# Weights of one projection loaded and used ahead of x tiles, results stored from the residual's buffer, and the last root on ScalarE

## The chip, the cores and the metric

The kernel runs on the 8 cores of one Trainium2 chip. Every core works on its own 2048 of the 16384 tokens, with 128 more on each side, and the cores exchange nothing. The metric is device time in microseconds (us) of the slowest core, the median of several runs.

## The reference

One layer of a hybrid encoder. What is computed, cut to what matters here:

```python
h = rmsnorm(x, pre_norm_g)
q, k, v, g_a, u_p, g_p = split(h @ w_in)          # 512, 128, 128, 512, 512, 512 columns
a = banded_attention(q, k, v, rel_bias, sink) * silu(g_a)     # |i-j| <= 128, 8 heads, 2 kv heads
p = multiscale_pool(u_p, pool_w, pool_scale) * silu(g_p)      # centred means over 2/4/8/16 minus the token
x = x + rmsnorm(concat([a, p]) @ w_out, post_norm_g)
```

x is (1, 16384, 1024) in float32, w_in is 1024 x 2304, w_out 1024 x 1024.

## The kernel before

A core holds 18 tiles of x, e = 0 to 17, of 128 tokens each, in four segments of four tiles (s = 0 to 3). The query blocks b = 0 to 15 and the result tiles t = 0 to 15 are tiles e = 1 to 16. Five engines run their own instruction streams and meet at semaphores. All streams are made from one list of words, ORDER_TEXT: each engine walks the list and issues its share of each word. The word `q.1.0` for instance is 8 matmuls on TensorE and a copy on ScalarE. So the list fixes the order on each engine, and a wait holds up all that stands behind it on that engine.

**The words that the text uses.** `xq.e` is the sum of squares of x tile e (ScalarE, line 709), `xr.e` its inverse root (GpSimd, lines 937 and 939, a power of -0.5), `xs.e` the scaling to bf16 (VectorE for e under 10, line 794), `xt.e` eight transposes on TensorE (line 543) and the copy into hT (VectorE, line 801). `cast.j` turns half-megabyte piece j of w_in into bf16 with the gain of the norm on it (ScalarE line 722, GpSimd line 933): pieces 0 and 1 are for k and v, 2 to 5 for q, 6 to 9 for u, 10 to 13 for g_a, 14 to 17 for g_p. `kt.e`, `k`, `v`, `q.s.c`, `u.s.c`, `ga.s.c`, `gp.s.c` are projections (8 matmuls of 512 columns per chunk c, line 600); `uh` is u for the 16 tokens at the segment's left edge (line 611); `qj.j` is the projection to q of segment 0 by one piece of weights, all four chunks at once (line 588). `qk.b.c` is the score matmul of a pair of heads (line 630), with the bias and the maximum on VectorE (line 844) and the exponential on ScalarE (line 772). The probabilities are then turned, by TensorE and VectorE (`pt`, lines 640 and 851) or by a DMA (`dt`, line 493); `pv` multiplies by v (line 653), `on` normalises, `ot` turns. `wa` and `yt` are the window sums of the pool group, on GpSimd and VectorE. `oh.t.half` is the output projection (line 688, `oi` its first half apart) with the square on ScalarE (line 778); `sr.t` the inverse root of the result's mean square (GpSimd, lines 943 and 945); `of.t` scales the result into `os_` (VectorE, line 909); `rs.t` adds x (GpSimd, line 1040); `st.t` stores. `warm` is a row of matmuls of the identity, 128 columns each, which nobody reads (line 604).

**Loads.** SyncE issues nearly all DMAs, in the order of its own stream. First comes the list FRONT: `early.j` is w_in piece j into a buffer that is free at the start, `slot.i` the i-th load of a ring of six 512 KB slots (x tiles 0 to 9 in this kernel), `bias.h` the relative bias of head h, read back from a table that ScalarE has written to DRAM (word `scr`; 192 KB each). After FRONT the ring is refilled: load i+6 is issued when the reader of load i is done. VectorE waits for bias 0, 4, 1, 5 at the first `qk` and for bias 2, 6, 3, 7 at the third.

**The end of a tile.** `of.t` writes `os_[:, t % 2]`, `rs.t` adds x from its ring slot in place in `os_`, `st.t` stores from `os_`. `of.t` waits for the store of tile t-2:

```python
if t >= 2:
    dve.wait_ge(sig[f"os{t % 2}"], 16 * (t // 2))
```

The ring slot is free once `rs.t` has run, so SyncE issues the next load of that slot ahead of the store. For tile 15 VectorE does the last multiply and add in one instruction per half (line 861), and for tile 14 it adds x to the second half (line 866).

Of the kernel before, what the change touches and what calls it, by code (L numbers as in the profile page):

```python
# [70 lines left out]
qk.0.1 xt.5 pt.0.0 xs.6 pt.0.1 q.0.2 xq.7 q.0.3 xq.8 xr.6 xr.7
qk.0.2 xr.8 xs.7 xq.9 k.1 v.1 xt.6 xs.8 xr.9
qk.0.3 xt.7 xt.8 cast.6 cast.7 cast.8 cast.9 pt.0.2 xs.9 pv.0.0
qk.1.0 pv.0.1 q.1.0 edge q.1.1 q.1.2 uh cast.10
qk.1.1 u.0.0 pv.0.2 wa.0.0.0 pt.0.3
qk.1.2 u.0.1 wout.0 yt.0.0 u.0.2 q.1.3 cast.11 wa.0.1.0 cast.12 wa.0.1.1 xt.9 cast.13 pt.1.0 wout.1
qk.1.3 u.0.3 yt.0.1 pt.1.1 cast.14 cast.15 pv.0.3 k.2 cast.16 wa.0.2.0 wa.0.2.1 on.0 ga.0.0 wa.0.2.2
qk.2.0 ga.0.1 pt.1.2 cast.17 gate.ga.0.0 gate.ga.0.1 yt.0.2 gate.ga.0.2 wout.2 wout.3 ga.0.2 ga.0.3 wa.0.3.0 wa.0.3.1 wa.0.3.2 pv.1.0
qk.2.1 gate.ga.0.3 ot.0 gp.0.0
qk.2.2 pv.1.1 pt.1.3 pt.2.0 gp.0.1 gate.gp.0.0 pv.1.2 pt.2.1  # L80
qk.2.3 u.1.0 wa.0.3.3 gate.gp.0.1 pv.1.3 yt.0.3 on.1 v.2 dt.3.0 dt.3.1 pt.2.2
qk.3.0 pp.0.0 pp.0.1 yt.1.0 u.1.1 wout.4 post.0.0 uc.1 gp.0.2 pv.2.0 pv.2.1
qk.3.1 pt.2.3 gate.gp.0.2 gate.gp.0.3 wa.1.0.0 wout.5 wout.6 post.0.1 wa.1.1.0 wa.1.1.1 gp.0.3 ga.1.0
qk.3.2 ga.1.1 pv.2.2 pv.2.3 u.1.2 on.2 ot.1 gate.ga.1.0 yt.1.1 u.1.3 wa.1.2.0 wa.1.2.1 wa.1.2.2 post.0.2 xq.10
qk.3.3 ot.2 post.0.3 xq.11 xq.12 xr.10 dt.3.2 pp.0.2 pv.3.0 dt.3.3 dt.4.0 yt.1.2 pp.0.3 ga.1.2 ga.1.3 post.1.0 gate.ga.1.1
# [1025 lines left out]
```

## Time and profile before

| what | us |
|---|---|
| median of 3 runs (lowest, highest) | 279.34 (278.86, 279.73) |
| the profiled execution's own time | 278.8 |
| its span, slowest core (core 6) | 277.7 |
| spans of the eight cores | 270.8 to 277.7 |
| TensorE / VectorE / ScalarE / GpSimd busy in the span | 247.9 / 181.3 / 177.6 / 147.1 |
| mean granted TensorE clock of core 6 | 0.990 |

The profile is of one execution on the slowest core, and all times in it count from the span's start. Around the span lie 1.1 us that the device time has on top. An engine's busy time is the union of its instructions; a row of several merged instructions gives the start, the length from the first start to the last end, and the count.

### The profile page before, as it was taken

The numbers are of one execution on the slowest core, as the hardware profiler recorded it, in microseconds if no ns is written. First come the engines' busy times: TensorE is split into PE (matmuls) and PEld (weight loads), VectorE is DVE, ScalarE is ACT, GpSimd is POOL, SyncE is SP. The second block draws the span as 40 slices with busy tenths as digits, with TensorE's granted clock in tenths as the row PEclk, the third lists the DMA queues.
The fourth block names the chain that finished last, engine by engine and source line by source line (L and its number), as shares of the span: only waits on it lengthen the run. The fifth ranks groups of instructions, "written<-read, shape, count | busy, mean of one in ns | idle before, by whom it ended". The sixth has DMA issues, their size and how long they took to land.

```text
span 277.7 us, 7500 instructions; the slowest of 8 cores (270.8 to 277.7 us)
## 1 busy us (share of the span) xinstructions
PE 247.9 (89%) x2010; PEld 146.0 (53%) x2010; DVE 181.3 (65%) x454; ACT 177.6 (64%) x458; POOL 147.1 (53%) x200
## 2 busy tenths in 40 slices
...
GB/s 123 310 335 283 253 234 361 297 193 165 286 318 146 44 157 169 110 234 136 356 112 75 165 79 233 110 54 260 110 337 222 77 67 201 209 115 228 113 146 158
DMA packets 55271, 52.63 MB, mean 190 GB/s; under 512 B 40448, under 2 KB 43168, under 8 KB 55232
## 3 DMA queue, kind: packets, MB, share of 16 engines
...
## 4 chain that ended last, share of the span: by engine, by line
PE 68%; DMA 15%; SPq 5%; issue 3%; POOL 2%; DVE 2%; ACT 1%; ACTq 1%; DVEq 0%; POOLq 0%
PE ring L600 31%; PE ring L688 19%; PE sS L630 6%; DMA sb_PT<-sb_P 5%; DMA sb_B<-tab_scr 4%; PE ob L653 4%; DMA y<-sb_os 3%; DMA sb_upT<-onehot 3%; SPq L456 3%; PE ring L640 2%; PE ring L543 1%; PE ring L576 1%; PE ring L566 1%; SPq L444 1%; PE ring L661 1%
## 5 line engine op out<-in xcount | busy, mean ns | idle before, releaser
L600 PE MATMUL ring<-sb_hT,sb_Win_b 128*128 128x512 bf16 (+4 forms) x608 | 111.7, 335 | 2.2 <-DVE sb_os L909 2.2
L772 ACT ACTIVATE sb_P<-sb_sc,sb_nm 128x385 bf16<-128x385 f32 x128 | 77.9, 610 | 42.5 <-DVE sb_nm L844 36.3
L844 DVE CUSTOM_DVE_ANT_0 sb_sc<-sS,sb_B 128x385 f32<-128x385 f32 x128 | 66.4, 555 | 32.0 <-PE sS L630 21.7
L600 PEld LDWEIGHTS ring<-sb_hT,sb_Win_b 128*128 128x128 bf16 x608 | 54.0, 98 | 48.0 <-issue 3.2
L688 PE MATMUL ring<-sb_Wout_b,sb_G 128*128 128x512 bf16 x256 | 60.0, 379 | 0.0
L688 PEld LDWEIGHTS ring<-sb_Wout_b,sb_G 128*128 128x128 bf16 x256 | 24.2, 98 | 25.8 <-issue 0.4
L630 PE MATMUL sS<-sb_kz,sb_qT 128*128 128x384 bf16 x128 | 32.5, 330 | 4.5 <-DVE sb_nm L844 4.2
L1040 POOL TENSOR_TENSOR sb_os<-sb_os,sb_slots 128x1024 f32<-128x1024 f32 (+1 forms) x15 | 34.1, 2288 | 3.6 <-DVE sb_os L909 3.6
L943 POOL TENSOR_SCALAR sb_r<-sb_ms 128x1 f32<-128x1 f32 x16 | 5.3, 331 | 50.5 <-ACT sb_junk L778 49.9
L1007 POOL TENSOR_TENSOR sb_ta<-sb_upT 128x527 f32<-128x527 f32 x16 | 17.0, 1065 | 16.4 <-ACT sb_upT L759 11.1
L751 ACT ACTIVATE sb_tt<-ring 128x512 f32<-128x512 f32 x32 | 18.6, 588 | 10.7 <-PE ring L600 8.3
L778 ACT ACTIVATE sb_junk<-ring 128x512 bf16<-128x512 f32 x32 | 18.8, 586 | 9.8 <-PE ring L688 9.2
L909 DVE SCALAR_TENSOR_TENSOR sb_os<-ring,sb_rstd,sb_gpost 128x512 f32<-128x512 f32 x30 | 21.1, 745 | 5.0 <-DMA y<-sb_os 3.5
L772 ACT ACTIVATION_READ_ACCUMULATOR sb_P<-sb_sc,sb_nm 128x1 f32 x128 | 23.9, 187 | 0.0
L820 DVE SCALAR_TENSOR_TENSOR sb_G<-sb_tt,ring 128x512 bf16<-128x512 f32 x32 | 21.5, 680 | 3.6 <-ACT sb_tt L751 3.6
L709 ACT ACTIVATE sb_junk<-sb_slots 128x1024 bf16<-128x1024 f32 x18 | 18.9, 1051 | 5.3 <-DMA sb_slots<-x_ext 5.1
L653 PEld LDWEIGHTS ob<-sb_v,sb_PT 128*128 128x128 bf16 x384 | 17.6, 99 | 7.8 <-issue 1.3
L653 PE MATMUL ob<-sb_v,sb_PT 128*128 128x64 bf16 x384 | 19.4, 195 | 0.9 <-DMA sb_PT<-sb_P 0.9
L801 DVE COPY sb_hT<-ring 128x1024 bf16<-128x1024 bf16 x18 | 12.2, 686 | 8.2 <-PE ring L543 8.2
L630 PEld LDWEIGHTS sS<-sb_kz,sb_qT 128*128 128x128 bf16 x128 | 10.8, 98 | 12.6 <-issue 6.5
L543 PE MATMUL ring<-sb_ident,sb_xb 128*128 128x128 bf16 x144 | 12.7, 242 | 4.7 <-DVE sb_xb L794 4.7
L877 DVE TENSOR_TENSOR sb_onorm<-ob,sb_rden 128x512 bf16<-128x512 f32 x16 | 11.1, 692 | 7.6 <-PE ob L653 5.1
...
## 6 DMA issues: line engine op xcount, KB each, us to landing
sb_slots<-x_ext SPq DMA_DIRECT2D x34, 512.0 KB, 6.5
y<-sb_os SPq DMA_DIRECT2D x14, 512.0 KB, 5.4
sb_slots<-w_in SPq DMA_DIRECT2D x8, 512.0 KB, 8.9
sb_slots<-w_out SPq DMA_DIRECT2D x8, 512.0 KB, 9.9
sb_Wout_b<-w_in SPq DMA_DIRECT2D x4, 512.0 KB, 16.2
sb_G<-w_in SPq DMA_DIRECT2D x4, 512.0 KB, 13.1
...
sb_os<-w_in SPq DMA_DIRECT2D x2, 512.0 KB, 7.8
```

The source lines that it names most:

```text
L600: m = pe.matmul(bank(tok)[:, off:off + m_], lhsT=Win_b[:, dk, wcol:wcol + 128], rhs=hT[:, dk, col:col + m_], start=(dk == 0), stop=(dk == 7))
L630: m = pe.matmul(sS[:, g, 1 - g:385 - g], lhsT=qT[s % 2][:, c, (b % 4) * 128:(b % 4 + 1) * 128], rhs=kz[:, g, b * 128:b * 128 + 384], start ...
L653: m = pe.matmul(ob[:, h * 64:(h + 1) * 64], lhsT=PT[:, (n - 1) % NPT, 3 * g + j, :], rhs=v[:, (b + j) % RING_V, 64 * g:64 * g + 64], start ...
L688: m = pe.matmul(bank(tok), lhsT=lhs, rhs=Wout_b[:, ek, half * 512:(half + 1) * 512], start=(ek == 4), stop=(ek == 3))
L709: act.activation(out=junk[:], in_=slot(("xs", e)), func=AF.Square, scale=1.0 / 32.0, accum_out=ms[:, e:e + 1]).then_inc(sig["act_sq"], 1)
L751: act.activation(out=tt[:, (n - 1) % 2, :], in_=bank(tok), func=AF.Tanh, scale=0.5).then_inc(sig["act_tanh"], 1)
L772: act.activation(out=P[:, (n - 1) % 3, 31 + 385 * g:416 + 385 * g], in_=sc[:, g, :], func=AF.Exp, bias=nm[:, g:g + 1], scale=-1.0, accum_o ...
L778: act.activation(out=junk[:, 0:512], in_=bank(tok), func=AF.Square, scale=1.0 / 32.0, accum_out=ms2[:, t, half:half + 1]).then_inc(sig["ac ...
L820: dve.scalar_tensor_tensor(out=G[s % 2][:, c + (4 if which == "gp" else 0), :], in0=tt[:, (n - 1) % 2, :], scalar=1.0, in1=bank(tok[1:]), ...
L844: dve.tensor_tensor_reduce(out=sc[:, g, :], in0=sS[:, g, 0:385], in1=B[:, 4 * g + c, ::-1], scale=-1.0, scalar=3e38, op0=ALU.add, op1=ALU. ...
L909: dve.scalar_tensor_tensor(out=os_[:, t % 2, cols], in0=bank(("oh", t, half)), scalar=rstd2[:, t:t + 1], in1=gpost[:, cols], op0=ALU.mult, ...
L1040: pool.tensor_tensor(out=os_[:, t % 2, 0:n], in0=os_[:, t % 2, 0:n], in1=slot(tok)[:, 0:n], op=ALU.add).then_inc(sig["pool_res"], 1)
```

## The change

1. **Order of the first loads.** In FRONT w_in pieces 5 to 8 (6 to 8 are for u) now stand ahead of all the biases, piece 9 among them, and x tiles 7 and 8 behind all of them. Slot 9 of the ring now holds w_in piece 10, and x tile 9 comes after it.
2. **u of segment 0 chunk by chunk.** A new word `uj.j` (j = 0 to 3) multiplies by w_in piece 6 + j as soon as it is cast, into four PSUM banks, as `qj` does for q. `u.0.c` is then only ScalarE's copy.
3. **Stores from the residual's slot.** `rs.t` writes its sum into the ring slot that held x, and the store reads from there. `of.t` waits for `rs` of tile t-2 and no longer for its store. The slot is free only when the store has landed: a new word `ld.t` makes SyncE wait for that and then load.
4. **Last tile.** The root of tile 15 is taken on ScalarE (Sqrt, with a Sqrt on a dummy operand right after the last exponential) and VectorE's reciprocal. GpSimd adds x to both halves of tile 14, and VectorE's add there is gone.
5. **36 more warm matmuls**, in three words of 12, around `uh` and `v.1`.
6. ORDER_TEXT is written anew from first to last word. The counts of the other instructions stay.

```diff
 FRONT_TEXT = """
-early.0 slot.0 early.1 slot.1 slot.2 slot.3 slot.4 slot.5 early.2 early.3 early.4 bias.0 slot.6 early.5 bias.4 bias.1 bias.5 slot.7 slot.8 bias.2
-    bias.6 bias.3 bias.7 slot.9 early.6 early.7 early.8 poolw.0 early.9
+early.0 slot.0 slot.1 slot.2 slot.3 early.1 slot.4 slot.5 early.2 early.3 early.4 slot.6 early.5 early.6 early.7 early.8 bias.0 bias.4 bias.1 bias.5
+    bias.2 early.9 bias.6 bias.3 bias.7 slot.7 poolw.0 slot.8 slot.9
 """
...
             if tok[0] == "st":
-                i = LOAD_NO["rs", tok[1]]
-                if i + NSLOT < len(LOADS):
-                    for name, n in slot_freed(LOADS[i]):
-                        sp.wait_ge(sig[name], n)
-                    load(i + NSLOT)
                 store(tok[1])
+            elif tok[0] == "ld":
+                t = tok[1]
+                sp.wait_ge(sig[f"os{t % 2}"], 16 * (t // 2 + 1))
+                load(LOAD_NO["rs", t] + NSLOT)
...
+            elif kind == "uj":
+                j = tok[1]
+                wait_job(6 + j)
+                if j == 0:
+                    pe.wait_ge(sig["dve_hT"], 6)
+                    for c in range(4):
+                        wait_bank(("u", 0, c))
+                for c in range(4):
+                    for dk in (2 * j, 2 * j + 1):
+                        m = pe.matmul(bank(("u", 0, c)), lhsT=Win_b[:, dk, 1280 + c * 128:1408 + c * 128], rhs=hT[:, dk, 136:648], start=(dk == 0), stop=(dk == 7))
+                    if j == 3:
+                        m.then_inc(sig["pe_group"], 1)
...
+                if tok == ("qk", 15, 3):
+                    act.activation(out=std15[:], in_=rstd[:, 0:1], func=AF.Sqrt).then_inc(sig["act_root"], 1)
...
+                if tok == ("oh", 15, 1):
+                    act.wait_ge(sig["act_sqo"], 32)
+                    act.wait_ge(sig["dve_s15"], 1)
+                    act.wait_ge(sig["act_root"], 1)
+                    act.activation(out=std15[:], in_=ms2[:, 15, 1:2], func=AF.Sqrt, bias=s15[:], scale=1.0).then_inc(sig["act_root"], 1)
...
                 landed(dve, tok)
+                dve.wait_ge(sig["act_root"], 2)
+                dve.reciprocal(out=rstd2[:, t:t + 1], in_=std15[:]).then_inc(sig["dve_root"], 1)
+                dve.wait_ge(sig["dve_root"], 1)
...
                         dve.wait_ge(sig["act_sqo"], 2 * t + half + 1)
+                        if half == 0:
+                            dve.tensor_scalar(out=s15[:], in0=ms2[:, t, 0:1], scalar1=EPS, scalar2=None, op0=ALU.add).then_inc(sig["dve_s15"], 1)
...
                 if t >= 2:
-                    dve.wait_ge(sig[f"os{t % 2}"], 16 * (t // 2))
+                    dve.wait_ge(sig["pool_res"], t - 1)
...
-                pool.tensor_tensor(out=os_[:, t % 2, 0:n], in0=os_[:, t % 2, 0:n], in1=slot(tok)[:, 0:n], op=ALU.add).then_inc(sig["pool_res"], 1)
+                pool.wait_ge(sig["dve_out"], 2 * t + 2)
+                pool.tensor_tensor(out=slot(tok), in0=os_[:, t % 2, :], in1=slot(tok), op=ALU.add).then_inc(sig["pool_res"], 1)
```

**The first loads on SyncE.** Before, from w_in piece 2 on (`sb_Wout_b` and `sb_G` are only the places where pieces 2 to 9 wait, `sb_B` is the bias, `sb_slots<-x_ext` an x tile, `sb_ta` the pool weights):

```order
L435 DMA sb_Wout_b<-w_in 128x2x512 x3
L456 DMA sb_B<-tab_scr 128x1x384 [waits scr]
L444 DMA sb_slots<-x_ext 128x1024 [waits dve_xb]
L435 DMA sb_Wout_b<-w_in 128x2x512
L456 DMA sb_B<-tab_scr 128x1x384 [waits scr] x3
L444 DMA sb_slots<-x_ext 128x1024 [waits dve_xb] x2
L456 DMA sb_B<-tab_scr 128x1x384 [waits scr] x4
L444 DMA sb_slots<-x_ext 128x1024 [waits dve_xb]
L435 DMA sb_G<-w_in 128x2x512 x3
L486 DMA sb_ta<-pool_w 128x4x128
L435 DMA sb_G<-w_in 128x2x512
```

and now:

```order
L443 DMA sb_Wout_b<-w_in 128x2x512 x3
L452 DMA sb_slots<-x_ext 128x1024 [waits dve_xb]
L443 DMA sb_Wout_b<-w_in 128x2x512
L443 DMA sb_G<-w_in 128x2x512 x3
L464 DMA sb_B<-tab_scr 128x1x384 [waits scr] x5
L443 DMA sb_G<-w_in 128x2x512
L464 DMA sb_B<-tab_scr 128x1x384 [waits scr] x3
L452 DMA sb_slots<-x_ext 128x1024 [waits dve_xb]
L495 DMA sb_ta<-pool_w 128x4x128
L452 DMA sb_slots<-x_ext 128x1024 [waits dve_xb]
L443 DMA sb_slots<-w_in 128x2x512 [waits dve_xb]
L452 DMA sb_slots<-x_ext 128x1024 [waits dve_xb]
```

Three pieces of u's weights moved ahead of all the biases, and the x tiles 7, 8 and 9 behind them.

**The same stretch on TensorE.** Before, from `v.1` to the first dense projections (`sS` are scores, `ob` the attention output; the x24 row is `q.1.0` to `q.1.2`, which need x tile 8):

```order
L576 MATMUL ring<-sb_Win_b,sb_hT 128x128 x16
L543 MATMUL ring<-sb_ident,sb_xb 128x128 x8
L630 MATMUL sS<-sb_kz,sb_qT 128x384
L633 MATMUL sS<-sb_mneg,sb_ones 128x128
L630 MATMUL sS<-sb_kz,sb_qT 128x384
L633 MATMUL sS<-sb_mneg,sb_ones 128x128
L543 MATMUL ring<-sb_ident,sb_xb 128x128 x16
L640 MATMUL ring<-sb_ident,sb_P 128x128 x6
L653 MATMUL ob<-sb_v,sb_PT 128x64 x6
L630 MATMUL sS<-sb_kz,sb_qT 128x384 x2
L653 MATMUL ob<-sb_v,sb_PT 128x64 x6
L600 MATMUL ring<-sb_hT,sb_Win_b 128x512 x24
```

and now, from the last two pieces of u (`uj.2`, `uj.3`, the x16 row) to `uh`, the turned probabilities and `v.1`:

```order
L608 MATMUL ring<-sb_hT,sb_Win_b 128x512 x16
L650 MATMUL sS<-sb_kz,sb_qT 128x384
L653 MATMUL sS<-sb_mneg,sb_ones 128x128
L650 MATMUL sS<-sb_kz,sb_qT 128x384
L653 MATMUL sS<-sb_mneg,sb_ones 128x128
L624 MATMUL ob<-sb_ident 128x128 x12
L631 MATMUL ring<-sb_hT,sb_Win_b 128x16 x32
L660 MATMUL ring<-sb_ident,sb_P 128x128 x6
L551 MATMUL ring<-sb_ident,sb_xb 128x128 x8
L660 MATMUL ring<-sb_ident,sb_P 128x128 x12
L584 MATMUL ring<-sb_Win_b,sb_hT 128x128 x16
L624 MATMUL ob<-sb_ident 128x128 x24
```

u's 32 matmuls of 512 columns and `uh`'s 32 of 16 columns moved ahead of `q.1.0`. Behind these rows come `qk.0.3`, `xt.7`, `xt.8` and then `q.1.0`.

**SyncE in the middle of the program**, at the first stores. Before (`y<-sb_os` is a store, `DMA_TRANSPOSE` a `dt`, `pool_res` counts the `rs`):

```order
L452 DMA sb_slots<-x_ext 128x1024 [waits pool_res]
L472 DMA y<-sb_os 128x1024 [waits pool_res]
L444 DMA sb_slots<-x_ext 128x1024 [waits pool_res]
L472 DMA y<-sb_os 128x1024 [waits pool_res]
L493 DMA_TRANSPOSE sb_PT<-sb_P 128x6x128 [waits act_exp,pe_group] x4
L444 DMA sb_slots<-x_ext 128x1024 [waits pool_res]
L472 DMA y<-sb_os 128x1024 [waits pool_res]
L493 DMA_TRANSPOSE sb_PT<-sb_P 128x6x128 [waits act_exp,pe_group] x6
```

and now (`os0` and `os1` count landed stores):

```order
L470 DMA y<-sb_slots 128x1024 [waits pool_res]
L502 DMA_TRANSPOSE sb_PT<-sb_P 128x6x128 [waits act_exp,pe_group] x3
L460 DMA sb_slots<-x_ext 128x1024 [waits os0]
L452 DMA sb_slots<-x_ext 128x1024 [waits os1]
L470 DMA y<-sb_slots 128x1024 [waits pool_res]
L502 DMA_TRANSPOSE sb_PT<-sb_P 128x6x128 [waits act_exp,pe_group] x4
L470 DMA y<-sb_slots 128x1024 [waits pool_res]
L452 DMA sb_slots<-x_ext 128x1024 [waits os0]
L460 DMA sb_slots<-x_ext 128x1024 [waits os1]
L502 DMA_TRANSPOSE sb_PT<-sb_P 128x6x128 [waits act_exp,pe_group] x6
```

The loads that stood ahead of the stores and waited for GpSimd's add now stand behind them and wait for the store's landing; the second store of these rows (tile 3) is followed by two such loads at once.

## Rows read from the trace of the kernel before

**Rows 1.** The page's busy time by engine, and the chain that ended last, by engine

```profile
PE 247.9 (89%) x2010; PEld 146.0 (53%) x2010; DVE 181.3 (65%) x454; ACT 177.6 (64%) x458; POOL 147.1 (53%) x200
...
PE 68%; DMA 15%; SPq 5%; issue 3%; POOL 2%; DVE 2%; ACT 1%; ACTq 1%; DVEq 0%; POOLq 0%
```

**Rows 2.** One 10 us stretch: busy of PE, PEld, DVE, ACT, POOL; granted clock, DMA share, GB/s

```profile
40.00:50.00 10.00, 6.91 (x74) 5.37 (x73) 6.70 (x16) 7.55 (x21) 4.39 (x9) 0.83 1.05 330
```

**Rows 3.** Waits from 50 us on for TensorE; one of ScalarE's (total, times, longest)

```profile
PE ring L600 <- DVE sb_os L909: 2.2, 1, 2.2
PE sS L630 <- DVE sb_nm L844: 1.2, 2, 0.9
PE ob L653 <- DMA sb_PT<-sb_P: 0.9, 1, 0.9
...
ACT sb_P L772 <- DMA sb_PT<-sb_P: 5.4, 2, 3.3
```

**Rows 4.** Timeline: first readers of loads that they had waited for

```profile
21.94 0.72 ACT L722 ACTIVATE sb_Win_b<-sb_Wout_b,sb_gpre 128x512 bf16<-128x512 f32 x1 [1.05 <-DMA sb_Wout_b<-w_in]
...
30.81 0.69 POOL L933 TENSOR_SCALAR sb_Win_b<-sb_Wout_b,sb_gpre 128x512 bf16<-128x512 f32 x1 [3.61 <-DMA sb_Wout_b<-w_in]
...
35.08 0.56 DVE L844 CUSTOM_DVE_ANT_0 sb_sc<-sS,sb_B 128x385 f32<-128x385 f32 x1 [1.56 <-DMA sb_B<-tab_scr]
...
43.41 0.56 DVE L844 CUSTOM_DVE_ANT_0 sb_sc<-sS,sb_B 128x385 f32<-128x385 f32 x1 [3.30 <-DMA sb_B<-tab_scr]
...
51.24 0.69 POOL L933 TENSOR_SCALAR sb_Win_b<-sb_G,sb_gpre 128x512 bf16<-128x512 f32 x1 [1.70 <-DMA sb_G<-w_in]
```

**Rows 5.** DMA issues of the whole span: count, KB each, median us to landing

```profile
y<-sb_os SPq DMA_DIRECT2D x14, 512.0 KB, 5.4
...
tab_scr<-sb_upT ACTq DMA_DIRECT2D x1, 256.0 KB, 7.5
```

**Rows 6.** Timeline of TensorE: q of segment 0, q of segment 1, uh

```profile
26.99 7.07 PE L588 MATMUL ring<-sb_hT,sb_Win_b 128*128 128x512 bf16 x32
...
49.39 5.65 PE L600 MATMUL ring<-sb_hT,sb_Win_b 128*128 128x512 bf16 x24
54.87 0.95 PE L611 MATMUL ring<-sb_hT,sb_Win_b 128*128 128x16 bf16 x32
```

**Rows 7.** The chain that ended last: start, us, what

```profile
56.16 1.73 PE ring L600 x8
...
63.90 0.45 PE ring L543 x8
...
129.62 8.52 DMA y<-sb_os
```

**Rows 8.** Timeline: one x tile's square, root, scaling and copy, near 40 us

```profile
40.53 1.05 ACT L709 ACTIVATE sb_junk<-sb_slots 128x1024 bf16<-128x1024 f32 x1
...
42.20 0.57 POOL L939 TENSOR_TENSOR sb_rstd<-sb_r,sb_nhalf 128x1 f32<-128x1 f32 x1
...
44.38 0.75 DVE L794 TENSOR_SCALAR sb_xb<-sb_slots,sb_rstd 128x1024 bf16<-128x1024 f32 x1
...
45.04 0.68 DVE L801 COPY sb_hT<-ring 128x1024 bf16<-128x1024 bf16 x1
```

**Rows 9.** Timeline: table load at the start, tile 14's first square, the last tile

```profile
3.74 1.28 ACT L701 ACT_TABLE_LOAD   x1 [3.74 <-issue]
...
265.90 0.60 ACT L778 ACTIVATE sb_junk<-ring 128x512 bf16<-128x512 f32 x1 [0.95 <-PE ring L688]
...
272.05 0.60 ACT L778 ACTIVATE sb_junk<-ring 128x512 bf16<-128x512 f32 x1 [0.18 <-PE ring L688]
...
272.84 0.70 DVE L901 TENSOR_TENSOR ring<-ring,sb_gpost 128x512 f32<-128x512 f32 x1 [0.16 <-ACT sb_junk L778]
...
273.36 0.56 POOL L945 TENSOR_TENSOR sb_rstd<-sb_r,sb_nhalf 128x1 f32<-128x1 f32 x1
...
274.09 1.41 DVE L861 SCALAR_TENSOR_TENSOR sb_os<-ring,sb_rstd,sb_slots 128x512 f32<-128x512 f32 x2
```

More of the change, by code:

```diff
@@ L70 @@
 qk.0.0
[L71 to L85, printed above, removed]
```

199 lines of the change are left out of this document (111 added, 88 removed).

## The prediction

> **What bounds the kernel now.** I read the page's busy times and the chain first: TensorE is busy for 247.9 of 277.7 us and carries 68% of the chain, no other engine over 66% of the span [rows 1]. So the time is TensorE's work plus its idle time, and an edit is worth what it takes from that idle time. Then the waits and the stretches, to see where the idle time lies. From 50 us on TensorE waits 2.2 + 1.2 + 0.9 = 4.3 us in all [rows 3]. Nearly all the rest lies ahead of 49.4 us, where the dense projections begin with q of segment 1 [rows 6]; from 40 to 50 us TensorE is busy for 6.91 of 10 us at a granted clock of 0.83 while the DMA share is 1.05 [rows 2]. The front is bound by loads. The end is a short serial tail of 5.6 us after the last matmuls begin to drain, at 272.05, to 277.7 [rows 9].
>
> What gates the front: VectorE stood 1.56 us for the first four biases, until 35.1, and 3.30 us for the last four, until 43.4 [rows 4]. These come in SyncE's order, so a load's arrival can be counted from what stands ahead of it. Between 43.4 and 51.2 five and a half half-megabyte loads arrived (x tile 9, w_in pieces 6 to 9, the 256 KB of pool_w): 7.8 us, 1.42 us each. Between 35.1 and 43.4 two x tiles and four biases: 8.3 - 2.8 = 5.5 us, so 1.37 us for a bias of 192 KB, nearly as much as for 512 KB. From 30.8 to 35.1 it was three biases, 1.43 us each.
>
> **Term 1, the front.** Now the same DMAs stand in another order, and I count again. Piece 5 of w_in arrived at 30.8 with one bias ahead of it [rows 4]; that bias is behind it now, so 29.4. The table write of ScalarE only changes place in that sum: it comes after the fifth square now, at about 20 us instead of 12.5, takes some 7.5 us [rows 5], and the biases, which SyncE can then issue from about 27.5 us, still have loads ahead of them in flight. Pieces 6, 7, 8: +4.3, 33.7. Four biases: +5.5, 39.2 for the first scores' bias (35.1 before). Four more and piece 9: +6.9, 46.1 (43.4 before). Then x tile 7 (47.5), pool_w (48.2), x tile 8 at 49.6, piece 10 (51.0), x tile 9 at 52.4. The check: by then all that had arrived at 51.2 before is there and piece 10 on top, 51.2 + 1.4 = 52.6.
>
> x tile 8 is what q of segment 1 needs. After it lands: square and read-out 1.2 us, root on GpSimd 1.0 (0.57 and a shorter one ahead of it, with their hand-over), scaling 0.75, then on VectorE the two score instructions of `qk.0.3` (2 x 0.56) and the copies of tiles 7 and 8 (2 x 0.68) [rows 4, 8]. 49.6 + 1.2 + 1.0 + 0.75 + 1.1 + 1.4 = 55.1 us for `q.1.0`, against 49.4, 5.7 us later. On ScalarE the square of tile 9 now stands ahead of the copy of `v.1`, whose bank `q.1.0` takes, and of the exponentials of `qk.0.3`. Tile 9 is there at 52.4, its square ends at 53.6, the copy at 54.0: 1.1 us short of becoming the gate.
>
> What TensorE has done by then that it had not before: 32 matmuls of 512 columns for u at 1.73 us per 8 [rows 7], 6.9 us, and `uh`, 0.95 us of which 0.8 are its own [rows 6]: 7.7 us. There is room for it: in the 9 us from the last bias to `q.1.0` TensorE has some 5 us to do. The 36 warm matmuls cost 2.0 us at 8 x 128 columns in 0.45 us [rows 7], up to twice that at the lower clock; the wait for x tile 8 covers them, and without it they would be 2.0 us on the path. **Front: 5.7 - 7.7 = -2.0 us.** Bounds: if x tile 8 comes so early that `q.1.0` starts at 49.4 as before, -7.7. If each load of the front takes 0.3 us more than counted, `q.1.0` is at about 59 and the front costs 2. I take the count, since its two checks agree to 0.2 us.
>
> **Term 2, the stores.** The 2.2 us are one place: `of.2` on VectorE waits for the store of tile 0, in flight for 8.52 us from 129.62, and a projection of segment 2 waits for the bank that `of.2` frees [rows 3, 7]. Now `of.2` waits for GpSimd's add of tile 0, over when that store is issued. **-2.2 us**, bounds -2.2 and 0 (another wait ends last there: the root of tile 2, behind two adds on GpSimd). The wait has not gone, though. It sits on SyncE, ten times, in front of the load of the slot; behind it in SyncE's stream stand DMA transposes, and for these ScalarE's next exponential and `pv` wait. A store lands in 5.4 us in the median [rows 5]. The transposes are issued about four pairs ahead of their use, so I take nothing for it; the rival below is this.
>
> **Term 3, the tail.** Before, VectorE's second product with the gain ended at 273.54 and GpSimd's root at 273.92, and the last two instructions began at 274.09 [rows 9]. Now the two products start about 0.1 us later, behind a one-column add, and end at about 273.6; ScalarE's root needs some 0.3 us after 272.74 and is ready; then comes a reciprocal of one column and the hand-over to the next instruction, 0.2 + 0.2: 274.0. **-0.1 us.** The table of the root has to be loaded after the last exponential. A table load took 1.28 us [rows 9]; with the dummy root 1.5, and ScalarE had 0.95 us idle there, so tile 14's squares come up to 0.6 us late, six microseconds ahead of the last one. I take 0, bounds 0 and +0.6. The Trainium skill (ScalarE: Activation LUTs, What ACT_TABLE_LOAD costs) counts 2.66 us for a switch with its drain; by it the squares would be 1.9 us late, still inside the six, and the sum stays.
>
> **Sum.** -2.0 - 2.2 - 0.1 = -4.3 us on the profiled execution's 278.8, so 274.5. That execution lies 0.5 us under the median of 279.34, which gives **275.0 us**. Other waits in the middle (1.2 and 0.9 us) may move by as much either way, since the whole order is new; I leave them at their sum.
>
> **The rivals.**
> - *The load order is no gate.* Tiles 7 and 8 arrive soon enough that `q.1.0` starts at about 49.4 again, and all of the 7.7 us is gained: 279.3 - 7.7 - 2.2 - 0.1 = 269.3. For it: TensorE waited for biases, not x tiles. Against: both tiles now stand behind all biases, and the DMA share leaves no gap.
> - *The front gives nothing.* `q.1.0` at 57.1, by later x tiles, by tile 9's square ahead of `v.1` (it decides from a landing at 53.5 on), or by the lower clock after the sparse stretch (24 matmuls took 5.65 us instead of 3 x 1.73 = 5.2 [rows 6, 7]): 277.0.
> - *The change does not do what it says.* Nothing in the front, and another wait in place of the store's: 279.3.
> - *Slower: SyncE stands behind landing stores.* Ten loads wait for a landing, one right behind its own store (tile 3). A late transpose made ScalarE wait for up to 3.3 us and TensorE for 0.9 [rows 3]. At 0.9 us in each of the ten places: 275.0 + 9.0 = 284.0. It decides from 0.5 us per place on: ten of these outweigh the 4.3 us and 0.8 more. Against it: in the kernel before the same stream held loads and stores between transposes, with only two such waits.
> - *A second table load*, between the last square and the root, if the root's table has no square. Then 1.28 us lie on the path [rows 9], less the 0.5 that ScalarE has to spare: 275.8. The Trainium skill says in the same page (Table sets: the hidden batching unit) that exponential and root are in different sets and that a switch is due each time; with its 2.66 us it would be 277.2. Only one load was seen for exponential, tanh, square and copy together.
>
> **Chances.** The forecast 0.38 (its own range 273 to 277), with a second table load 0.05, all gained 0.14, front nothing 0.20, no effect 0.09, slower 0.14. The range runs from 270.5 to 279.8: it leaves out the best case's end and the slower rival. A measurement of this kernel tells a difference from 0.3% on, 0.8 us. Faster 0.38 + 0.05 + 0.14 + 0.20 = 0.77, same 0.09, slower 0.14.
>
> **What would show it.** In the changed profile: the first scores' bias near 39 us and the last near 46; u's 32 matmuls and `uh` ahead of `q.1.0`, and this near 55 with TensorE idle or warming for several us ahead of it; no wait of line 934 (`of`) for a store; on SyncE waits for stores of some microseconds, and ScalarE's waits for DMA transposes about as long as before (5.4 us); one more table load near 265 us and none after it; the last two VectorE instructions 0.1 us closer to the last square. I am wrong in the front if `q.1.0` starts before 52 or after 57, and in the middle if TensorE's waits behind it sum to over 4 us or under 1.

## The result, and the profile after

| | median us (lowest, highest) | to the kernel before, 95% interval |
|---|---|---|
| before | 279.53 (278.86, 280.56) | 1 |
| changed kernel | 276.01 (275.94, 277.47) | 0.9883 [0.9838, 0.9928] |
| changed kernel, measured anew beside e10 to e12 | 276.88 (276.05, 280.09) | 0.9951 [0.9912, 0.9990] |

The kernel became faster, by 0.5 to 1.2%. The forecast of 275.0 us lay 1.0 us below the first measurement and 1.9 us below the second. The second lies beside the 277.0 us of the rival "the front gives nothing", and the front, counted at -2.0 us, did give nothing. So it is in part luck that the time fell into the forecast's own range. Single executions of every kernel, in which the cores of one die show a lower granted clock and take several per cent longer, are left out of all ratios and means here. The span of the slowest core went from 277.7 to 274.9 us, and that core is number 4 now, no longer number 6.

Page of the changed kernel, busy times and chain, for [rows 1]:

```profile
PE 249.5 (91%) x2046; PEld 148.5 (54%) x2046; DVE 184.3 (67%) x455; ACT 179.5 (65%) x461; POOL 147.1 (54%) x199
...
PE 75%; DMA 15%; SPq 4%; issue 2%; ACT 1%; DVE 1%; ACTq 0%; DVEq 0%
```

TensorE's share of the chain rose from 68% to 75%. Its stretches on core 4, for [rows 2] (us, busy time with the count, granted clock, DMA share, GB/s):

```profile
40.00:50.00 10.00, 8.52 (x100) 1.00 0.97 293
50.00:60.00 10.00, 8.45 (x103) 1.00 0.59 183
60.00:70.00 10.00, 10.00 (x78) 1.00 0.83 220
70.00:100.00 30.00, 27.91 (x235) 1.00 0.78 229
```

From 40 to 50 us TensorE does more than before, at full clock. What is new is idle time behind it, 1.55 us from 50 to 60 and 2.1 us from 70 to 100, where the kernel before had next to none. The waits of TensorE from 50 us on, core 4, for [rows 3] (us in total, times, longest):

```profile
PE ring L681 <- ACT sb_upT L779: 1.7, 1, 1.7
PE ring L660 <- ACT sb_P L792: 1.2, 1, 1.2
PE ring L620 <- DVE sb_hT L828: 0.7, 1, 0.7
PE ring L551 <- DVE sb_xb L821: 0.4, 1, 0.4
PE ring L620 <- DVE sb_G L907: 0.4, 1, 0.4
PE ob L673 <- DMA sb_PT<-sb_P: 0.3, 1, 0.3
```

The wait for `sb_os` is gone. Behind `q.1.0` the waits of this core sum to 2.6 us (1.7 + 0.4 + 0.3 and one of 0.2), inside the 1 to 4 us that the prediction allowed. The 1.7 us are new: a turning of `on` needs the bank that ScalarE's copy of `u.1.0` frees. That copy stands behind the square of x tile 11, which waited for its load. ScalarE at that place:

```profile
89.27 1.06 ACT L729 ACTIVATE sb_junk<-sb_slots 128x1024 bf16<-128x1024 f32 x1 [3.95 <-DMA sb_slots<-x_ext]
90.33 0.57 ACT L779 COPY sb_upT<-ring 128x512 f32<-128x512 f32 x1
```

The front of core 4, for [rows 4, 6]: GpSimd, ScalarE, VectorE and TensorE, each in order of time (start, length, then in brackets the idle time ahead and what ended it):

```profile
48.65 0.62 POOL L1004 CAST sb_poolw_b<-sb_ta 128x512 bf16<-128x512 f32 x1 [2.66 <-DMA sb_ta<-pool_w]
49.49 0.23 POOL L962 TENSOR_SCALAR sb_r<-sb_ms 128x1 f32<-128x1 f32 x1 [0.23 <-POOL sb_poolw_b L1004]
50.41 1.07 POOL L1032 TENSOR_TENSOR sb_ta<-sb_upT 128x527 f32<-128x527 f32 x1
52.25 0.57 POOL L964 TENSOR_TENSOR sb_rstd<-sb_r,sb_nhalf 128x1 f32<-128x1 f32 x1
...
47.85 1.06 ACT L729 ACTIVATE sb_junk<-sb_slots 128x1024 bf16<-128x1024 f32 x1 [0.83 <-DMA sb_slots<-x_ext]
50.10 1.04 ACT L729 ACTIVATE sb_junk<-sb_slots 128x1024 bf16<-128x1024 f32 x1
53.28 1.06 ACT L729 ACTIVATE sb_junk<-sb_slots 128x1024 bf16<-128x1024 f32 x1 [2.05 <-DMA sb_slots<-x_ext]
...
41.20 0.56 DVE L871 CUSTOM_DVE_ANT_0 sb_sc<-sS,sb_B 128x385 f32<-128x385 f32 x1 [3.37 <-PE sS L653]
52.88 0.67 DVE L858 SCALAR_TENSOR_TENSOR sb_yT<-sb_ta,sb_upT 128x512 bf16<-128x512 f32 x1
53.47 0.74 DVE L821 TENSOR_SCALAR sb_xb<-sb_slots,sb_rstd 128x1024 bf16<-128x1024 f32 x1
55.09 1.28 DVE L828 COPY sb_hT<-ring 128x1024 bf16<-128x1024 bf16 x2
...
56.62 1.89 PE L620 MATMUL ring<-sb_hT,sb_Win_b 128*128 128x512 bf16 x8 [0.70 <-DVE sb_hT L828]
```

The last row is `q.1.0`. The squares are those of x tiles 7, 8 and 9. The loads came nearly as counted on this core: tile 7 at 47.85 (47.5 forecast), pool_w at 48.65 (48.2), tile 9 at 53.28 (52.4), tile 8 by 50.10 (49.6). The cores differ by more than that: pool_w lands between 45.96 and 49.91 and tile 9 between 50.16 and 53.84, in the mean 0.5 and 0.4 us sooner than counted, and on core 6, from whose rows the count was made, 1.7 and 1.4 us later. The first scores, at 41.20, waited for TensorE and not for a bias (39.2 forecast), and those of the third pair for no bias either. SyncE's part, for [rows 5] (KB each, median us to landing):

```profile
y<-sb_slots SPq DMA_DIRECT2D x14, 512.0 KB, 3.4
sb_B<-tab_scr SPq DMA_DIRECT2D x8, 192.0 KB, 6.7
tab_scr<-sb_upT ACTq DMA_DIRECT2D x1, 256.0 KB, 10.1
```

The table write took 10.1 us and not 7.5. VectorE waited for no bias, but that does not show that the write cost nothing: SyncE stood behind it until 29.0 us, so that x tile 7 was issued only at 37.53, and the chain that ended last leads through both (start, us, what):

```profile
18.84 10.10 DMA tab_scr<-sb_upT
...
37.53 10.18 DMA sb_slots<-x_ext
```

From 30 to 45 us the DMA share was 0.94 on this core and 0.99 to 1.03 on the other seven, where it was 1.02 to 1.05 on all cores before. So the load queue ran nearly full, and what the wait cost stays open.

The tail of core 4, for [rows 9], first ScalarE, then VectorE:

```profile
262.25 1.28 ACT L795 ACT_TABLE_LOAD   x1
263.54 0.20 ACT L795 ACTIVATE sb_std<-sb_rstd 128x1 f32<-128x1 f32 x1
263.65 0.58 ACT L800 ACTIVATE sb_junk<-ring 128x512 bf16<-128x512 f32 x1
...
269.03 0.60 ACT L800 ACTIVATE sb_junk<-ring 128x512 bf16<-128x512 f32 x1 [0.17 <-PE ring L708]
269.92 0.29 ACT L807 ACTIVATE sb_std<-sb_ms,sb_s 128x1 f32<-128x1 f32 x1 [0.20 <-ACT sb_junk L800]
...
270.76 1.41 DVE L888 SCALAR_TENSOR_TENSOR sb_slots<-ring,sb_rstd,sb_slots 128x512 f32<-128x512 f32 x2 [0.17 <-DVE sb_rstd L883]
```

One core can mislead here, since which core ends last differs from run to run. So this table takes the mean of the eight cores, from each core's rows: the first dense matmul of `q.1.0`, TensorE's idle time (length less busy time) per stretch, the start of the last row of output matmuls, and the mean and the highest span.

| kernel | ratio to before | q.1.0 starts | idle 60-100 | 100-150 | 150-262 | last matmuls start | span: mean, highest |
|---|---|---|---|---|---|---|---|
| before | 1 | 47.9 | 0.06 | 2.14 | 0.41 | 265.5 | 274.1, 277.7 |
| changed | 0.9883 | 56.0 | 1.00 | 0.07 | 0.66 | 264.7 | 273.3, 274.9 |
| changed, e9 | 0.9951 | 55.7 | 1.16 | 0.08 | 0.88 | 265.2 | 273.9, 275.8 |
| e1 stores, tail | 0.9867 | 48.5 | 0.07 | 0.40 | 0.38 | 264.0 | 272.3, 274.9 |
| e2 order, front | 1.0003 | 56.1 | 1.41 | 0.07 | 1.74 | 267.1 | 276.2, 278.5 |
| e3 wait put back | 0.9928 | 55.7 | 1.14 | 0.07 | 0.45 | 264.3 | 272.9, 275.3 |
| e12 e1 and warm | 0.9857 | 48.6 | 0.12 | 0.35 | 0.36 | 263.7 | 272.1, 274.2 |

Of the 2.8 us by which the highest span fell, the mean over the cores accounts for 0.8: the changed kernel ends nearer together, 1.6 us between mean and highest where it was 3.6.

### The profile page after: what moved, and what is told of

It reads as the page before. It is cut to its first block, busy times and chain, and to the rows that moved or that the text cites. A ratio compares the mean times of both kernels' runs of the same rounds, so it can differ in the third digit from the quotient of the medians.

```text
span 274.9 us, 7578 instructions; the slowest of 8 cores (271.1 to 274.9 us)
## 1 busy us (share of the span) xinstructions
PE 249.5 (91%) x2046; PEld 148.5 (54%) x2046; DVE 184.3 (67%) x455; ACT 179.5 (65%) x461; POOL 147.1 (54%) x199
## 4 chain that ended last, share of the span: by engine, by line
PE 75%; DMA 15%; SPq 4%; issue 2%; ACT 1%; DVE 1%; ACTq 0%; DVEq 0%
PE ring L620 35%; PE ring L708 18%; PE sS L650 7%; DMA sb_os<-w_in 5%; DMA sb_slots<-x_ext 4%; PE ob L673 4%; DMA tab_scr<-sb_upT 4%; DMA sb_PT<-sb_P 3%; SPq L464 3%; PE ring L584 2%; PE ring L574 2%; PE ring L660 2%; PE ring L551 2%; PE ring L681 1%; PE ring L691 1%
## 5 line engine op out<-in xcount | busy, mean ns | idle before, releaser
L620 PE MATMUL ring<-sb_hT,sb_Win_b 128*128 128x512 bf16 (+4 forms) x576 | 104.2, 332 | 1.1 <-DVE sb_hT L828 0.7
L620 PEld LDWEIGHTS ring<-sb_hT,sb_Win_b 128*128 128x128 bf16 x576 | 50.7, 98 | 43.0 <-issue 1.8
L1070 POOL TENSOR_TENSOR sb_slots<-sb_os,sb_slots 128x1024 f32<-128x1024 f32 x14 | 33.8, 2426 | 0.0
L968 POOL TENSOR_SCALAR sb_r<-sb_ms 128x1 f32<-128x1 f32 x15 | 4.5, 302 | 54.5 <-ACT sb_junk L800 54.3
L650 PE MATMUL sS<-sb_kz,sb_qT 128*128 128x384 bf16 x128 | 31.9, 327 | 0.8 <-DVE sb_nm L871 0.7
L821 DVE TENSOR_SCALAR sb_xb<-sb_slots,sb_rstd 128x1024 bf16<-128x1024 f32 x10 | 8.6, 858 | 11.3 <-POOL sb_rstd L964 10.1
```

Source lines behind the costliest of these rows:

```text
L620: m = pe.matmul(bank(tok)[:, off:off + m_], lhsT=Win_b[:, dk, wcol:wcol + 128], rhs=hT[:, dk, col:col + m_], start=(dk == 0), stop=(dk == 7))
L650: m = pe.matmul(sS[:, g, 1 - g:385 - g], lhsT=qT[s % 2][:, c, (b % 4) * 128:(b % 4 + 1) * 128], rhs=kz[:, g, b * 128:b * 128 + 384], start ...
L1070: pool.tensor_tensor(out=slot(tok), in0=os_[:, t % 2, :], in1=slot(tok), op=ALU.add).then_inc(sig["pool_res"], 1)
```

## The experiments

**The change in halves: e1 and e2.** e1 is the kernel before with the reloads and stores of the change, the split of tile 14 and the root on ScalarE, in the old order of words and loads. The ten `ld` words are set into it, and since they stand behind the stores, each store is now issued ahead of the reload of its slot. Three of the ten (cut):

```diff
-qk.7.1 xq.15 u.2.2 yt.2.0 dt.6.2
-qk.7.2 dt.6.3 dt.7.0 wa.2.0.0 yt.2.1 oh.4.0
+qk.7.1 xq.15 u.2.2 yt.2.0 dt.6.2 ld.0 ld.1
+qk.7.2 dt.6.3 dt.7.0 ld.2 wa.2.0.0 yt.2.1 oh.4.0
```

> The kernel before with the second half of the change alone: results in the residual's buffer, the reload behind the store's landing, the split last tiles, the root of tile 15 on ScalarE; word order and load order as before (the reload words are added two pairs or more behind each store). Theory A (the gain of 2.8 us in the span is the store wait; the front gave nothing, since q of segment 1 came some 7.7 us later for 7.7 us of work): all of the gain is here, span 2 to 3 us below the kernel before, 276.5 or so, and no wait of L934 for a store. Theory B (the front gave the 2.0 of the prediction and the store wait was worth less than its 2.2, another wait took its place): within 1 us of before, 278.5 to 279.5.

e2 is the kernel before with the new ORDER_TEXT less its `ld` words, the new FRONT and the code of `uj`.

> The kernel before with the first half of the change alone: the new word order, the new load order and u piece by piece; results still go through the two output buffers, so of waits for the store of two tiles earlier, and the root of tile 15 is on GpSimd. Theory A (front worth nothing, stores worth the gain): 279 to 281, with TensorE waits of 2 us or more behind the store waits in the middle. Theory B (front worth its 2.0): 277.3, or 275 if the new order also hides the store waits.

Measured: e1 275.74 us, 0.9867 [0.9801, 0.9933]. e2 279.37 us, 1.0003 [0.9974, 1.0032]. All of the gain is in e1 and none in e2, as theory A had it. The mean span of the eight cores, over all executions, says more: 274.7 us before, 272.3 in e1, 276.0 in e2, and 273.7 and 273.9 in the two measurements of the changed kernel. So the new order costs 1.3 us in the mean, which the slowest core does not show, and the other half brings 2.4. In the kernel before each of the eight cores has the wait of a segment 2 projection for `sb_os`, 0.5 to 2.6 us long; in e1 it is at most 0.2 us. The mean idle time from 100 to 150 us falls from 2.14 to 0.40. In one point theory A is wrong: e2, which keeps the store wait, has no idle time there either (0.07). VectorE still waits there for stores, 2.5 to 4.6 us in all, but TensorE does not stand for it until late: near 259 us the output matmuls of five cores wait 0.2 to 0.9 us for `sb_os`. Besides, e2 loses 1.4 us from 60 to 100, 1.3 us more than before from 150 on, and the last two instructions start 2.5 to 2.7 us behind the last square (2.0 before).

**What removed the stall in e1.** e1 holds two things: `of.2` waits no longer for the store of tile 0, and that store is issued ahead of its slot's reload. The traces bear on which of them counts. First the kernel before, `of.2` on core 6; then e1 on core 6, the first two stores' issue, their time to landing, and `of.2`:

```profile
138.30 1.41 DVE L909 SCALAR_TENSOR_TENSOR sb_os<-ring,sb_rstd,sb_gpost 128x512 f32<-128x512 f32 x2 [2.95 <-DMA y<-sb_os]
...
125.96 2.23 SPq L469 DMA_DIRECT2D y<-sb_slots  x2
DMA to landing us min/median/max: 5.3/5.5/5.7
132.07 1.41 DVE L933 SCALAR_TENSOR_TENSOR sb_os<-ring,sb_rstd,sb_gpost 128x512 f32<-128x512 f32 x2
```

Before, the store was in flight for 8.5 us on this core, with its slot's reload issued just ahead of it and the next tile's 1.4 us behind it, and `of.2` could have run 5.7 us after its issue. In e1 the first two stores land within 5.1 to 5.7 us on all eight cores, and `of.2` starts 6.1 us after the issue. So the old wait would have been over before `of.2` in e1 too, by 0.4 us or more. What took the stall away is, by these rows, that the store lands some 3 us sooner; removing the wait was not needed for it. e1 with the old wait put back was not run.

**The store wait by itself: e3.** The changed kernel with the old wait on top of the new one:

```diff
                     dve.wait_ge(sig["pool_res"], t - 1)
+                    dve.wait_ge(sig[f"os{t % 2}"], 16 * (t // 2))
```

> The changed kernel with one wait put back: of of tile t waits for the landing of the store of tile t-2, on VectorE, as before; all else is the change. Theory A: the wait is worth what it cost before, 2.2 us or more in 278.2 and up, since of.2 stands one pair behind the issue of tile 0's store. Theory B (the wait cost TensorE nothing that another wait does not cost): within 0.8 us of the changed kernel.

Measured: 277.51 us, 0.9928 [0.9892, 0.9963], between the two measurements of the changed kernel. Its trace has no wait of VectorE for a store from 100 us on, and the idle time from 100 to 150 us stays at 0.07. Theory B holds in the new order: the stores have landed when `of` comes to them, as the rows of e1 say for the old one. The stall in the middle is removed by either half of the change, so that part of the gain cannot be had twice.

**What holds q of segment 1: e4 to e7.** e4 puts the work of u back behind `q.1.0` to `q.1.2`, with the same loads:

```diff
-qk.0.1 uj.2 uj.3 u.0.0 u.0.1 xs.6 xq.7 edge
+qk.0.1 xs.6 xq.7 edge
...
-qk.1.1 q.1.1
+qk.1.1 q.1.1 uh u.0.0 wa.0.0.0
```

> The changed kernel, same load order, with u of segment 0, its 16-column head, and the first window sums on GpSimd put back behind q.1.0 to q.1.2. Theory A (q of segment 1 is held by x tile 8 and pool_w landing, and by the order on GpSimd and ScalarE, not by u's work): q.1.0 starts at 55 to 56 as in the changed kernel, and the 7.7 us of u lie behind it: 283 or so. Theory C (u's own work and the window sums in GpSimd's stream hold q.1.0 back): q.1.0 starts 3 us or more earlier, and the time is 276 to 280.

Measured: 285.63 us, 1.0235 [1.0166, 1.0304]. `q.1.0` starts at 55.7 in the mean, as with u ahead of it (56.0), and the last matmuls start 9.5 us later than in the changed kernel. The work of u ahead of `q.1.0` is hidden, as the prediction said, and theory C is out.

e5 changes only the order on GpSimd and VectorE; the cast of pool_w becomes a word `pw` of its own:

```diff
-qk.0.2 warm.12.4 xq.8 xr.7 uh wa.0.0.0 xq.9 pt.0.0 xt.6 xr.8 xr.9 xs.7 pt.0.1 pt.0.2 v.1 warm.12.7 u.0.2 yt.0.0 warm.12.5 xs.8
-qk.0.3 xt.7 xt.8 wa.0.1.0 wa.0.1.1 cast.10 pv.0.0 pv.0.1
+qk.0.2 warm.12.4 xq.8 xr.7 uh xq.9 pt.0.0 xt.6 xr.8 xs.7 pt.0.1 pt.0.2 v.1 warm.12.7 u.0.2 warm.12.5 xs.8 pw wa.0.0.0 xr.9
+qk.0.3 xt.7 xt.8 yt.0.0 wa.0.1.0 wa.0.1.1 cast.10 pv.0.0 pv.0.1
```

> The changed kernel, same load order. On GpSimd the roots of x tiles 7 and 8 stand ahead of the cast of pool_w and of the first window sum, and on VectorE the scaling of tile 8 ahead of the first y tile. Theory D (the order on GpSimd holds q of segment 1: in the changed kernel's trace the cast of pool_w waits 2.66 us for its load ahead of the root of tile 7, and the window sum of 1.07 us stands ahead of the root of tile 8): q.1.0 starts at 54.5 to 55 in place of 56.0 in the mean of the cores, and the time falls by about 1 us. Theory E (the landing of x tiles 8 and 9 is the gate): q.1.0 and the time as in the changed kernel within 0.5 us.

Measured: 277.16 us, 0.9931 [0.9899, 0.9962], no faster than the changed kernel. `q.1.0` starts at 55.5 in the mean, 0.2 to 0.5 us sooner. In its trace, core 4, tile 8 is scaled 1.1 us sooner, at 52.38 in place of 53.47, but then VectorE waits for the fourth pair's scores (`qk.0.3`), which TensorE reaches at 53.12, behind `v.1` and 24 warm matmuls, as it did in the changed kernel (53.01):

```profile
52.38 0.94 DVE L821 TENSOR_SCALAR sb_xb<-sb_slots,sb_rstd 128x1024 bf16<-128x1024 f32 x1
53.65 0.56 DVE L871 CUSTOM_DVE_ANT_0 sb_sc<-sS,sb_B 128x385 f32<-128x385 f32 x1 [0.34 <-PE sS L653]
54.61 1.28 DVE L828 COPY sb_hT<-ring 128x1024 bf16<-128x1024 bf16 x2
```

e6 leaves the words and moves loads, with x tiles 7 and 8 ahead of the last three biases:

```diff
-    bias.2 early.9 bias.6 bias.3 bias.7 slot.7 poolw.0 slot.8 slot.9
+    bias.2 early.9 slot.7 slot.8 bias.6 bias.3 bias.7 poolw.0 slot.9
```

> The changed kernel, same word order. In the load order x tiles 7 and 8 stand ahead of the last three biases; pool_w stays behind them and lands about when it did. Theory D (GpSimd's order behind pool_w): q.1.0 within 0.5 us of the 56.0 of the changed kernel, since the root of tile 7 still stands behind the cast of pool_w. Theory E (landing of x tile 8): q.1.0 earlier by up to 3 us and the time with it. If the biases were the gate of the second pair's scores, these come later by up to 3 us and the time grows.

Measured: 280.65 us, 1.0069 [1.0040, 1.0098], slower than both kernels. `q.1.0` starts at 59.6 in the mean, 3.6 us later. Now the biases are the gate, first on VectorE (two waits on core 4, for the first and for the third pair of heads), and pool_w, which has one x tile more ahead of it, lands 1.7 us later. Rows of e6, VectorE and GpSimd:

```profile
40.81 0.56 DVE L871 CUSTOM_DVE_ANT_0 sb_sc<-sS,sb_B 128x385 f32<-128x385 f32 x1 [3.41 <-DMA sb_B<-tab_scr]
49.31 0.56 DVE L871 CUSTOM_DVE_ANT_0 sb_sc<-sS,sb_B 128x385 f32<-128x385 f32 x1 [1.68 <-DMA sb_B<-tab_scr]
50.36 0.61 POOL L1004 CAST sb_poolw_b<-sb_ta 128x512 bf16<-128x512 f32 x1 [3.39 <-DMA sb_ta<-pool_w]
```

The expectation that pool_w would land when it did overlooked that tile. Neither theory's number came: what decided here was a third thing, named in the expectation only as a condition. An earlier tile 8 by itself does not bring `q.1.0` forward; what it would bring with the biases in time isn't shown.

e7 takes both edits, with the squares of tiles 7 and 8 ahead of the exponentials of the third pair and that of tile 9 behind those of the fourth:

```diff
-qk.0.1 uj.2 uj.3 u.0.0 u.0.1 xs.6 xq.7 edge
+qk.0.1 uj.2 uj.3 xq.7 u.0.0 u.0.1 xs.6 xq.8 edge
```

> Both edits of the two kernels above, and on ScalarE the squares of x tiles 7 and 8 ahead of the exponentials of qk.0.2 and that of tile 9 behind those of qk.0.3; the warm matmuls on two of the three places are left out. With x tiles 7 and 8 there 2 to 3 us sooner and nothing ahead of their roots, q.1.0 should start near 53 by both theories together (3 us sooner than in the changed kernel), and the time be 273 to 274. If it starts there and the time stays at 276, what TensorE gains at q.1.0 is given back behind it (exponentials, hT copies or the pieces of the gate weights come late).

Measured: 280.51 us, 1.0046 [1.0020, 1.0072]. `q.1.0` starts at 57.5 in the mean, not at 53. I had an order in mind in which nothing waits ahead of the roots, and in its trace VectorE waits 3.3 us for a bias on core 0 instead. In the changed kernel the biases, pool_w, tile 8, tile 9, and the order on three engines all come due close together. In e5 to e7 freeing one showed the next, and biases and pool_w that came later put `q.1.0` 3.6 us (e6) and 1.5 us (e7) behind.

**The warm matmuls: e8** is the changed kernel without the words `warm.12.4`, `warm.12.5` and `warm.12.7`.

> The changed kernel without its 36 warm matmuls of 128 columns between 46 and 56 us. The prediction's step says that the wait for x tile 8 covers them: q.1.0 and the time unchanged within 0.5 us, unless the clock right behind falls. Rival: they cost their own 2.0 us, and the time falls to 274. Second rival: without them the granted clock from 56 us on is lower, and the time grows by up to 1 us.

Measured: 278.02 us, 0.9946 [0.9919, 0.9974]. `q.1.0` starts at 56.0 as before, so they are hidden and don't cost their 2.0 us. On cores 3 and 6 the granted clock between 50 and 60 us was 0.66 and 0.83, where it was 1.00 on all cores of the changed kernel. On core 6 `q.1.0` then took 3.57 us for 8 matmuls:

```profile
54.23 0.61 PE L551 MATMUL ring<-sb_ident,sb_xb 128*128 128x128 bf16 x8 [1.23 <-DVE sb_xb L821]
56.53 3.57 PE L620 MATMUL ring<-sb_hT,sb_Win_b 128*128 128x512 bf16 x8 [0.85 <-DVE sb_hT L828]
60.27 1.89 PE L620 MATMUL ring<-sb_hT,sb_Win_b 128*128 128x512 bf16 x8
```

On the two cores this costs 0.8 and 1.7 us. That the kernel's time grows by it isn't shown, as 0.9946 lies between the two ratios of the changed kernel.

**The root: e10, beside e9.** e9 is the changed kernel again, on the same chip as e10 to e12. e10 takes the root of tile 15 back to GpSimd:

```diff
-                dve.wait_ge(sig["act_root"], 2)
-                dve.reciprocal(out=rstd2[:, t:t + 1], in_=std15[:]).then_inc(sig["dve_root"], 1)
-                dve.wait_ge(sig["dve_root"], 1)
+                dve.wait_ge(sig["pool_rstd2"], t + 1)
```

> The changed kernel once more, as it is, so that the three kernels beside it are compared on the same chip in the same hour. 0.988 to 0.990 of the kernel before.

> The changed kernel with the root of tile 15 on GpSimd again, and without the dummy root behind the last exponential, so without the second table load. The prediction's step (the root on ScalarE gives 0.1 us, the table load is hidden): within 0.3 us of the changed kernel, 0 to 0.3 us slower. Rival (the root on ScalarE is what brought the tail and most of the gain): 1 us or more slower. Second rival (the table load delays tile 14's squares up to the end): 0.5 us or more faster.

Measured: e9 276.88 us, 0.9951 [0.9912, 0.9990]; e10 278.27 us, 0.9970 [0.9933, 1.0006]. The intervals overlap, but the traces are plain. From the last square to VectorE's last two instructions it is 1.72 to 1.73 us on every core of the changed kernel, 2.03 to 2.04 on every core before, and 3.24 to 3.26 on every core of e10:

```profile
273.00 0.70 DVE L915 TENSOR_TENSOR ring<-ring,sb_gpost 128x512 f32<-128x512 f32 x1 [0.16 <-ACT sb_junk L798]
275.47 1.41 DVE L879 SCALAR_TENSOR_TENSOR sb_slots<-ring,sb_rstd,sb_slots 128x512 f32<-128x512 f32 x2 [1.77 <-POOL sb_rstd L959]
```

VectorE waits 1.77 us for the root, since GpSimd now adds x to both halves of tile 14 and begins the root only at 274.29, when these adds are done. e10 also leaves out the dummy root and so the table load. The split of the work on tile 14 and the root on ScalarE belong together: alone the first costs 1.2 us in the tail.

**The reload right behind its store: e11.** Each `ld.t` directly behind `st.t`, for example:

```diff
-qk.6.0 q.2.2 ot.4 st.1
+qk.6.0 q.2.2 ot.4 st.1 ld.1
```

> The changed kernel with each of the ten reloads of a slot right behind the store of that slot in SyncE's stream, so that SyncE stands for a whole landing (3.4 us in the median) ten times instead of 3.7 us in all. Theory A (SyncE's transposes are issued early enough; the stand costs nothing): within 0.8 us of the changed kernel. Rival of the prediction (0.9 us per place): 5 us or more slower, with TensorE waiting for transposed P in several places.

Measured: 290.08 us, 1.0408 [1.0348, 1.0468], 13.2 us above e9. SyncE's waits for stores in the changed kernel:

```profile
SPq L507 <- DMA y<-sb_slots: 3.7, 3, 2.4
```

and in e11, core 7, with those of TensorE and ScalarE for transposed P from 60 us on (in the changed kernel 0.3 and 4.8 us on core 4):

```profile
SPq L507 <- DMA y<-sb_slots: 31.0, 10, 5.5
...
PE ob L673 <- DMA sb_PT<-sb_P: 7.5, 5, 2.0
...
ACT sb_P L792 <- DMA sb_PT<-sb_P: 17.4, 5, 5.6
```

The prediction's slower rival is a real mechanism: SyncE stands 31 us, the transposes behind it come late, ScalarE waits for them and then TensorE. Over ten places it is 1.3 us each. The changed kernel avoids it by the place of the `ld` words alone.

**The better half with warm matmuls: e12** is e1 with 48 warm matmuls (24 + 12 + 12) in three words, not 40 as the expectation says. The first word:

```diff
-    xt.4 bias kt.2 kt.3 cast.2 cast.3 qj.0 qj.1 v.0 qj.2 cast.4 cast.5 xs.5 qj.3 xr.5 k.0 zero q.0.0 q.0.1 xq.6
+    xt.4 bias kt.2 kt.3 cast.2 cast.3 qj.0 qj.1 v.0 qj.2 warm.24.2 cast.4 cast.5 xs.5 qj.3 xr.5 k.0 zero q.0.0 q.0.1 xq.6
```

> The kernel of the stores and the tail alone (old word order and load order), with 40 warm matmuls of 128 columns in three places where TensorE stood idle between 30 and 46 us. In the stores-only kernel two of the cores had a granted clock of 0.50 and 0.66 from 35 to 40 us, behind a wait of 3.5 us for the fifth w_in piece, and these two ended last, 274.1 and 274.9 us, against 269.2 to 273.1 on the others. Theory W (the clock that the idle time costs sets the slowest core): 274 to 275, below the changed kernel. Rival (the warm matmuls take as much on the other cores as they give, or the late piece itself is the delay): 275.5 to 277.

Measured: 275.19 us, 0.9857 [0.9806, 0.9907], against 276.88 and 0.9951 [0.9912, 0.9990] for the changed kernel beside it: the fastest of all. In e1 core 7 had

```profile
26.70 5.34 PE L595 MATMUL ring<-sb_hT,sb_Win_b 128*128 128x512 bf16 x24
35.50 3.57 PE L595 MATMUL ring<-sb_hT,sb_Win_b 128*128 128x512 bf16 x8 [3.46 <-POOL sb_Win_b L957]
```

and a granted clock of 0.72 from 30 to 40 us, and four other cores were under 1.00 somewhere from 30 to 50 us. In e12 all eight are at 1.00 from 30 to 50 us. Against e1 (275.74) the half microsecond can't be told from none, so what the warm matmuls bring there stays open. That the old order, front included, beats the new one is plainer in the mean span of the cores: 271.8 to 272.4 us in every execution of e12, 272.0 to 272.9 in e1, and 273.1 to 274.8 in the changed kernel beside e12.

## Why the prediction was right in its time and wrong in a step

**Front, forecast -2.0: failed.** The step was "5.7 - 7.7". The 7.7 us hold, since u and `uh` are hidden there (e4). The delay of `q.1.0` was mis-sized: 8.1 us in the mean of the cores and 8.7 on core 6, not 5.7. Of the 2.4 us in the mean, 1.5 lie in the start of the count: 49.4 us was the start on core 6, the latest of the eight, and their mean is 47.9. The other 0.9 us is `q.1.0` at 56.0 and not 55.1, though the loads came 0.4 to 0.5 us sooner in the mean than counted. On core 6 they came 1.4 to 1.7 us later, and `q.1.0` started at 58.1. What was missing besides is what stands ahead of tile 8's steps in each engine's stream: on core 4 its square began at 50.10, half a microsecond behind the landing I had counted, since exponentials were ahead; its root ended at 52.82, 1.0 us late, behind a window sum; its scaling began at 53.47, 1.7 us late, behind the first y tile. I had laid the steps end to end as if each engine were free. e5 shows that clearing one of these queues isn't enough.

**Behind the front, forecast 0: failed by 1 us.** "I leave them at their sum" was the step. TensorE idles 1.0 us more between 60 and 100 us than before in the mean; on core 4 x tile 11, late, holds the copy of `u.1.0`. Front and order together cost 0.4 + 0.9 us up to 100 us, so the rival "the front gives nothing" (277.0) describes the outcome there. Of the causes that it named only later x tiles were seen, and clearly on core 6 alone; on core 4 its rows point to the order on three engines.

**Stores, forecast -2.2: the size was right for core 6, the mechanism was not.** e1 takes 1.7 us of idle time off the mean, and no core has more than 0.2 us of that wait. But the prediction had it that `of.2` need no longer wait for the store, with the store as late as before. In e1 the store itself lands in time, after 5.1 to 5.7 us in place of 8.5, and the new order removes the stall without the new stores (e2) and with the old wait (e3). That the size came out is luck.

**Tail, forecast -0.1:** the last two instructions stand 0.3 us nearer to the last square. One table load was seen, none after it. The end of the span didn't follow: from the last square to the end it is 5.66 us before and 5.67 after in the mean, as the last stores now end 0.3 us later behind them. In e1, with the same tail in the old order, it is 5.38 us; why is not shown. The Trainium skill (ScalarE: Activation LUTs, What ACT_TABLE_LOAD costs) adds 1.38 us of drain to the load itself; here the load began at 262.25, right behind the last exponential's row, took 1.28 us, and the dummy root began at 263.54, right behind it, so no drain is seen.

**The sum.** Between the two profiled executions -2.8 us came instead of -4.3. It is more than the mean of the cores gives, -0.8 us up to the last matmuls: 0.4 in the front and -0.9 of idle time from 60 to 262 us make -0.5 of it, and 0.3 stay unexplained. The profiled core 6 had the longest wait for the store but one, and lost it. The mean of the cores would have forecast less.

**The slower rival** was given 0.14. Its mechanism was right, its price even low (0.9 us a place, 1.3 measured), and my reason against it, transposes issued about four pairs ahead, holds only as long as the landing is over: 3.7 us of standing in three places against 31.0 in ten.
